# Modulation rows in eight buffers, first norm columns transposed on TensorE, one bias load shared by two queues

### What does this kernel compute?

```python
mod = silu(c) @ w_ada[l] + b_ada[l]            # 6 x 1024 values for the latents
mod_c = silu(c_ctx) @ w_ada[l] + b_ada[l]      # the same for the context
sh1, sc1, gt1, sh2, sc2, gt2 = split(mod, 6)
h = rms(x, n1_g) * (1 + sc1) + sh1             # likewise for the context
q, k, v, ... = h @ w_in[l]                     # heads of three kinds: A, N, R
o_a = gqa(...)                                 # A: 6 heads
o_n = neigh_attn(..., rpb)                     # N: 4 heads, scores + bias from rpb, masked by column
o_r = retention(...)                           # R: 6 heads
x = x + gt1 * (merge(o_a, o_n, o_r) @ w_out[l])
h2 = rms(x, n2_g) * (1 + sc2) + sh2
x = x + gt2 * moe(h2)                          # 16 experts, top 2 in the best group of 4
```

### Which lines change?

The rows of the modulation jobs from 6 on lie in R3 on four groups of partitions (0, 32, 64, 96) in two halves, eight buffers in all; the last small product writes to the same partitions of its bank. GpSimd fetches the bias rows of jobs 6 to 13 at once and stores a row without waiting for it. The first norm's shift and scale columns are transposed on TensorE from the rows of jobs 0 to 3, into PSUM bank 6, and VectorE makes the norm columns from them; before, they were read back from DRAM scratch. The bias rows of layer 1 are fetched half by SyncE, ahead of its weight loads for job 21 and the output projection, half by GpSimd.

```diff
 ADA_BLOCK = tuple(_ada_first)
 N_FIRST = 6
 
-ADA_RUNS = ((6, 14),)
+ADA_BATCH_ENDS = (13, 20, 21, 23)
 
 
 def q_tiles(l):
...
 
             if job < N_FIRST:
                 return Z[0:2, job * HALF:(job + 1) * HALF]
-            if job == 20:
-                return R1[0:2, 1, HALF:]
-            if 16 <= job < 20:
-                row = R3[0:2, 0, :] if job < 18 else R1[0:2, 0, :]
-                return row[:, (job % 2) * HALF:(job % 2 + 1) * HALF]
-            return R3[0:2, 1, (job % 2) * HALF:(job % 2 + 1) * HALF]
+            return R3[ada_at(job):ada_at(job) + 2, 1, (job % 2) * HALF:(job % 2 + 1) * HALF]
+
+        def ada_at(job):
+
+            return 0 if job < N_FIRST else 32 * (job // 2 % 4)
+
+        def rows_known(job):
+
+            last = next(b for b in ADA_BATCH_ENDS if job <= b)
+            return 16 * row_uses(last - (last - job) % 2)
 
         def norm_buf(n):
 
...
                         tile(t, n_ov)
                     eng.nop()
             eng.nop()
+
+        def bias_rows(eng, l, t, signal):
+
+            v = R3[:].rearrange("p a b -> p (a b)").rearrange("p (h t k c) -> p h t k c", h=4, t=2, c=GRID_W)
+            for r in range(2):
+                for h in range(4):
+                    row = (l * 4 + h) * 15 + 7 - (2 * t + r)
+                    eng.dma_start(v[r * GRID_W:(r + 1) * GRID_W, h, t],
+                                  near_d[row:row + 4].rearrange("k q c -> q k c")).then_inc(signal, 16)
 
         block = ctx.enter_context(nc.Block())
 
...
                          g["w_in"][l].rearrange("(p k) c -> p k c", k=KD)[:, :, n * HALF:n * HALF + c])
                 if l == 0:
                     ada(ADA_RET)
+                else:
+                    sp.wait_ge(bias_spread, 32)
+                    sp.wait_ge(proj_mm, PROJ_BEFORE[l] + len(PROJ[l]))
+                    bias_rows(sp, l, 0, in_bias_sp)
                 ada(ADA_MERGE[l])
                 for n in range(N_WOUT):
                     b = WOUT0[l] + n
...
             def ada_total(job):
 
                 pe.wait_ge(ada_kept, job + 1)
-                mm(ps[0:2, ada_bank(job), :], const("parts"), ada_partial(job), start=True, stop=True).then_inc(w_used, 1)
+                mm(ps[ada_at(job):ada_at(job) + 2, ada_bank(job), :], const("parts"), ada_partial(job), start=True, stop=True).then_inc(w_used, 1)
 
             def ada(jobs):
                 for job in jobs:
...
             ada(ADA_START)
             rows_transposed(0)
             rows_transposed(1)
+            pe.wait_ge(ada_ev, ADA_START[-1] + 1)
+            for m in range(2):
+                for k in range(KD):
+                    last = tp(ps[:, 6, (m * KD + k) * 2:(m * KD + k + 1) * 2],
+                              Z[0:2, D * m:D * (m + 1)].rearrange("p (c k) -> p k c", k=KD)[:, k, :], ident[0:2, 0:2])
+            last.then_inc(colT_mm, 1)
             ada(ADA_NORM)
             for l in range(DEPTH):
                 nq = q_tiles(l)
...
                                             in1=rows[2 * s], op0=ALU.mult, op1=ALU.mult))
                 tt(rowbuf[:, n % 2, :], rowbuf[:, n % 2, :], rows[2 * s + 1], ALU.add).then_inc(row_ready, 1)
 
+            def first_norm_cols():
+
+                made = ps[:, 6, 0:4 * KD].rearrange("p (m k s) -> p m s k", m=2, k=KD)
+                dve.wait_ge(colT_mm, 1)
+                dve.wait_ge(in_cols, 16)
+                V.tensor_copy(cols[:, 1:4:2, :], made[:, 0])
+                V.scalar_tensor_tensor(out=cols[:, 0:4:2, :], in0=made[:, 1], scalar=1.0,
+                                       in1=cols[:, 4, :].unsqueeze(1).to_broadcast([P, 2, KD]), op0=ALU.add,
+                                       op1=ALU.mult).then_inc(cols_ready, 1)
+                dve.wait_ge(cols_ready, 1)
+
             def norm_cols(l):
 
-                dve.wait_ge(in_cols, 16 * 5 * (l + 1))
+                dve.wait_ge(in_cols, 16 * 6)
                 V.scalar_tensor_tensor(out=cols[:, 0, :], in0=cols[:, 0, :], scalar=1.0, in1=cols[:, 4, :],
                                        op0=ALU.add, op1=ALU.mult)
                 V.scalar_tensor_tensor(out=cols[:, 2, :], in0=cols[:, 2, :], scalar=1.0, in1=cols[:, 4, :],
...
                 if job < N_FIRST:
                     dve.wait_ge(in_brow_first, 16)
                 else:
-                    dve.wait_ge(in_brow[job % 2], 16 * row_uses(20 - job % 2 if 14 <= job <= 20 else job))
+                    dve.wait_ge(in_brow[job % 2], rows_known(job))
                 dve.wait_ge(w_used, ADA_BLOCK[job] + 1)
-                tt(modrow(job), ps[0:2, ada_bank(job), :], modrow(job), ALU.add).then_inc(ada_ev, 1)
+                tt(modrow(job), ps[ada_at(job):ada_at(job) + 2, ada_bank(job), :], modrow(job), ALU.add).then_inc(ada_ev, 1)
 
             def ada_moved(jobs):
                 for job in jobs:
...
 
             def bias(l):
 
-                dve.wait_ge(in_bias, 16 * 16 * (l + 1))
+                dve.wait_ge(in_bias, 16 * (24 if l else 16))
+                if l:
+                    dve.wait_ge(in_bias_sp, 16 * 8)
                 v = R3[:].rearrange("p a b -> p (a b)").rearrange("p (n k) -> p n k", k=GRID_W)
                 tt(v, v, const("mask").unsqueeze(1).to_broadcast([P, 32, GRID_W]), ALU.add).then_inc(bias_ready, 1)
 
...
                     dve.wait_ge(in_tables, 16)
                     dve.wait_ge(in_const, 16 * N_CONST_LOADS)
                     link(V.tensor_scalar(qk_gain[:, :, 0, :], qk_gain[:, :, 0, :], HD ** -0.5, None, ALU.mult))
+                    first_norm_cols()
                     ada_parts_kept(ADA_NORM[0])
                     ada_biased(ADA_NORM[0])
                     ada_parts_kept(ADA_NORM[1])
-                    norm_cols(0)
                 else:
                     combine(0, (0,))
                     combine(0, (1,))
...
                 l, n = job // N_ADA, job % N_ADA
                 dma(mod_d[l, :, n * HALF:(n + 1) * HALF], modrow(job)).then_inc(mod_out[job % 2], 16)
 
-            def modulation_out(jobs):
-                for job in jobs:
-                    pool.wait_ge(ada_ev, job + 1)
-                    l, n = job // N_ADA, job % N_ADA
-                    dma(mod_d[l, :, n * HALF:(n + 1) * HALF], modrow(job)).then_inc(mod_out[job % 2], 16)
-                    pool.wait_ge(mod_out[job % 2], 16 * row_uses(job))
-                    if any(first <= job and job + 2 < end for first, end in ADA_RUNS):
-                        brow(job + 2)
+            def rows_out_done(last):
+
+                pool.wait_ge(mod_out[last % 2], 16 * row_uses(last))
+                pool.wait_ge(mod_out[1 - last % 2], 16 * row_uses(last - 1))
 
             def norm_cols(l):
 
...
             def gates(l, k):
                 for s in range(2):
                     dma(moe_gate[s] if k else R1[:, s, :], bcast(mod_d[l, s, (3 * k + 2) * D:(3 * k + 3) * D])).then_inc(in_gate, 16)
-
-            def bias(l):
-
-
-                v = R3[:].rearrange("p a b -> p (a b)").rearrange("p (h t k c) -> p h t k c", h=4, t=2, c=GRID_W)
-                for t in range(2):
-                    for r in range(2):
-                        for h in range(4):
-                            row = (l * 4 + h) * 15 + 7 - (2 * t + r)
-                            dma(v[r * GRID_W:(r + 1) * GRID_W, h, t],
-                                near_d[row:row + 4].rearrange("k q c -> q k c")).then_inc(in_bias, 16)
 
             dma(Z[0:2, 0:N_FIRST * HALF], bcast(g["b_ada"][0, 0:N_FIRST * HALF], 2)).then_inc(in_brow_first, 16)
             dma(token[:], g["ids"]).then_inc(in_const, 16)
...
             dma(rpb_pad[:, 48:79], g["na_rpb"].rearrange("l h r c -> (l h r) c")).then_inc(in_rpb, 16)
             pool.wait_ge(in_rpb, 16)
             dma(rpb_d, rpb_pad).then_inc(rpb_out, 16)
+            dma(cols[:, 4, :], g["norm1_g"][0].rearrange("(p k) -> p k", k=KD)).then_inc(in_cols, 16)
             for jobs in (ADA_START, ADA_NORM):
                 a, b = jobs[0] * HALF, (jobs[-1] + 1) * HALF
                 pool.wait_ge(ada_ev, jobs[-1] + 1)
                 dma(mod_d[0, :, a:b], Z[0:2, a:b]).then_inc(mod_out_first, 16)
                 pool.wait_ge(mod_out_first, 16 if jobs == ADA_START else 32)
-                if jobs == ADA_START:
-                    norm_cols(0)
             pool.wait_ge(row_ready, NT)
             pool.wait_ge(in_const, 16 * N_CONST_LOADS)
             pool.wait_ge(rpb_out, 16)
...
                 nq = q_tiles(l)
                 pool.wait_ge(bias_spread, 32)
                 pool.wait_ge(proj_mm, PROJ_BEFORE[l] + len(PROJ[l]))
-                bias(l)
+                for t in range(LT) if l == 0 else (1,):
+                    bias_rows(pool, l, t, in_bias)
 
                 for t in range(OV_MAX[l]):
                     dma(y_d[l].rearrange("(p n) d -> p n d", n=SLOT_T[l])[:, TILES[l] + t, :], g["zeros"]).then_inc(y_zero, 16)
                 pool.wait_ge(score_mm, UNITS_BEFORE[l] + len(UNITS[l]))
```

(16 more changed lines are left out.)

### What does the profiler show before the change?

How to read it: one execution, slowest core, us unless ns; L and a number is a source line. 1 busy time by engine, 2 the same in 40 slices (tenths; PEclk the granted TensorE clock), 3 DMA queues, 4 the chain that set the end, 5 groups by cost and what they waited for, 6 DMA issues and landing times.

```text
span 1362.6 us, 13705 instructions
## 1 busy us (share of the span) xinstructions
PE 1077.2 (79%) x5288; PEld 620.2 (46%) x5288; DVE 498.6 (37%) x1014; ACT 363.9 (27%) x707; POOL 119.0 (9%) x190
## 2 busy tenths in 40 slices
PE   2599999976999699999877279998577687778760
PEld 0178785632455355555332168876334232233220
DVE  2453466654555243333000563475544401000002
ACT  2242227553021033323100452245511001000001
POOL 1100003001101300000000200030000100000001
PEclk9799999988997799999998569998787699899995
DMA  9951328038416999999998832354034499999963
GB/s 326 383 168 62 123 67 290 17 120 309 174 70 258 378 351 357 342 359 354 428 427 334 289 134 71 124 171 155 5 124 165 162 420 428 426 428 428 427 260 123
DMA packets 73607, 341.90 MB, mean 251 GB/s; under 512 B 6420, under 2 KB 8499, under 8 KB 61244
## 3 DMA queue, kind: packets, MB, share of 16 engines
q1 hardware_dynamic: 55712, 284.18, 53.8%
q0 software_dynamic: 16960, 53.88, 11.1%
q10 hardware_dynamic: 864, 2.87, 0.6%
HBM read 326.07 MB, written 24.67 MB: 257 GB/s over the span
## 4 chain that ended last, share of the span: by engine, by line
PE 54%; DMA 23%; DVE 12%; ACT 5%; issue 3%; SPq 2%; POOL 1%; POOLq 0%; DVEq 0%; ACTq 0%
DMA sb_ring<-in_w_exp 17%; PE ps L856 16%; PE ps L789 6%; PE ps L631 5%; PE ps L632 5%; PE ps L633 5%; DVE sb_r L1367 3%; PE ps L576 2%; DVE sb_z L1367 2%; PE ps L697 2%; SPq L493 2%; PE ps L669 1%; DMA sb_ring<-in_w_ada 1%; PE ps L897 1%; PE ps L684 1%
## 5 line engine op out<-in xcount | busy, mean ns | idle before, releaser
L856 PE MATMUL ps<-sb_ring,sb_z 128*64 128x512 f32 (+2 forms) x1216 | 293.0, 614 | 37.6 <-DMA sb_ring<-in_w_exp 33.6
L856 PEld LDWEIGHTS ps<-sb_ring,sb_z 128*64 128x64 f32 (+2 forms) x1216 | 112.2, 143 | 200.9 <-issue 200.4
L631 PE MATMUL ps<-sb_win_hi,sb_h_hi 128*128 128x512 f32 (+3 forms) x368 | 142.9, 388 | 24.2 <-DVE sb_win_lo L1367 22.2
L632 PE MATMUL ps<-sb_win_lo,sb_h_hi 128*128 128x512 f32 (+3 forms) x368 | 141.2, 384 | 0.0
L633 PE MATMUL ps<-sb_win_hi,sb_h_lo 128*128 128x512 f32 (+3 forms) x368 | 140.8, 382 | 0.0
L897 PE MATMUL ps<-sb_ring,sb_r 128*64 128x512 f32 (+1 forms) x480 | 97.0, 675 | 33.6 <-DMA sb_ring<-in_w_exp 33.6
L1367 DVE TENSOR_TENSOR sb_win_lo<-sb_ring,sb_win_hi 128x512 fp32r<-128x512 f32 (+1 forms) x112 | 73.0, 671 | 119.6 <-ACT sb_win_hi L1086 119.6
L1086 ACT ACTIVATE sb_win_hi<-sb_ring 128x512 fp32r<-128x512 f32 (+1 forms) x112 | 66.9, 616 | 143.8 <-PE ps L633 143.7
L1860 DVE COPY sb_z<-ps 128x512 f32<-128x512 f32 x20 | 13.8, 692 | 229.9 <-PE ps L897 219.0
L631 PEld LDWEIGHTS ps<-sb_win_hi,sb_h_hi 128*128 128x128 f32 x368 | 72.6, 197 | 40.9 <-issue 19.4
L789 PE MATMUL ps<-sb_ring,sb_transposed 128*128 128x512 f32 x192 | 88.0, 616 | 3.9 <-ACT sb_transposed L1050 2.7
(11 more groups left out here) (209 smaller groups left out, 1315.1 us busy)
## 6 DMA issues: line engine op xcount, KB each, us to landing
sb_ring<-in_w_exp SPq DMA_DIRECT2D x96, 2048.0 KB, 18.0
sb_ring<-in_w_ada SPq DMA_DIRECT2D x24, 2048.0 KB, 12.4
sb_ring<-in_w_in SPq DMA_DIRECT2D x10, 2048.0 KB, 19.8
y_scratch<-sb_z POOLq DMA_DIRECT2D x20, 512.0 KB, 10.7
sb_ring<-in_w_out SPq DMA_DIRECT2D x4, 2048.0 KB, 10.1
y_scratch<-in_zeros POOLq DMA_DIRECT2D x15, 512.0 KB, 14.9
sb_z<-mod_scratch POOLq DMA_DIRECT2D x10, 512.0 KB, 5.9
sb_ring<-in_w_in SPq DMA_DIRECT2D x2, 1536.0 KB, 6.9
```

The source lines that it names most:

```text
L631: mm(o, x_hi, w_hi[:, lo:hi], start=(k == 0), stop=False)
L632: mm(o, x_hi, w_lo[:, lo:hi], start=False, stop=False)
L856: last = mm(ps[at, m, :], xgT[n % 2][:, k, at], ring[:, blocks[half] % RING, k * F:(k + 1) * F], start=(k == 0), stop=(k == KD - 1))
```

### How long did it take before?

| what | value |
|---|---|
| median of 3 runs | 1366.4 us (1363.89 to 1371.6) |
| the profiled execution: time, span | 1364.36 us, 1362.6 us |
| TensorE busy, mean granted clock | 1077.2 us (79% of the span), 0.900 |
| VectorE, ScalarE, GpSimd busy | 498.6, 363.9, 119.0 us |
| DMA moved, mean rate | 341.90 MB, 251 GB/s |
| shares of the chain of waits | PE 54%, DMA 23%, DVE 12%, ACT 5% |
| layer 1, the score batch of four products at 923.99 us | 1.13 us |
| layer 0's projection: first product | starts at 64.84 us |

### What was expected?

The kernel was taken as a chain of stages in which TensorE stands still for small DMAs; 4.2, 4.6 and 6 us sum to 14.8 us, some to be lost, giving 1353 us, range 1343 to 1363.

### What happened to the run time?

New time over old: 0.9886, so faster.

| | before | changed |
|---|---|---|
| median time, first measurement | 1367.89 us (4 runs) | 1352.12 us (4 runs) |
| ratio, 95% interval | 1 | 0.9886, [0.9861, 0.9911] |
| median time, second measurement | 1365.98 us (7 runs) | 1349.94 us (4 runs) |
| ratio, 95% interval | 1 | 0.988, [0.986, 0.9901] |
| profiled execution: time, span | 1364.36 us, 1362.6 us | 1351.16 us, 1349.3 us |

The account below looks back on a forecast made before the run.

Parts of the forecast that it names:

- three waits of TensorE on small DMAs: At the first norm columns, layer 0's modulation rows and layer 1's bias: each wait counts in full, 14.8 us together.
- First norm columns: Kernel start: VectorE no longer waits 4.63 us for columns through DRAM; scaling starts at 53.6 instead of 57.85, 4.2 us.
- The forecast's other step: Kernel start: the sixteen small transposes cost nearly nothing, before the last two modulation jobs while their weights are landing.
- Modulation rows: Layer 0: VectorE's bias row wait until 321.50 goes, 3.1 to 3.4 us, plus most of a slow batch's 1.5; 4.6 together.
- Layer 1's attention bias: Layer 1: two queues issue eight transfers each, rows land by about 921; 3.30 us idle and slow batches go, together 6.
- three slow batches: Behind layer 1's bias wait: score batches that took 2.08 us take 1.13, three batches, 2.7 us.
- a loss of about 1 to 2 us: Whole kernel: some gain lost to SyncE loads meeting weights and zero fills, and perhaps less clock for a busier TensorE.
- The danger named: Whole kernel: TensorE, idle less often, loses 2% of granted clock, 21 us, ending at 1373 us; chance of slower 0.04.

### Why was the prediction right?

The forecast was 1353 us and 1352.12 was measured. That the two times agree within 1 us is in part luck. The forecast stood on 1366.4 us for the kernel before and so meant 13.4 us less; the two measurements gave 15.8 us less (from 1367.89) and 16.0 (from 1365.98). The gain was forecast 2.4 to 2.6 us too small.

The forecast took three waits of TensorE on small DMAs, each with work behind it, and priced each by its gap, the second and third also by the half-speed batches that followed it. All three waits went, and the kernel gained at each of them. Each was tested, alone or taken out.

**First norm columns: right in kind, too small.** The first norm's scale and shift columns went through DRAM, and VectorE waited for them. The forecast was 4.2 us: VectorE would scale at 53.6 instead of 57.85. With the columns transposed on TensorE the first projection product came at 59.19 us instead of 64.84, 5.65 sooner; taking the transposes out of the finished kernel cost 5.1 us (1349.94 to 1355.04). The term was mis-sized in two places. VectorE went to its scaling right after it had copied the last partial sums, at 52.81, which makes 5.0 us. And ScalarE had begun its half of the scaling at 45.91, while the last weights were landing, so that from VectorE's scaling to the first product it took 6.38 us instead of 6.99. Part of the 5.65 belongs to this one pair of traces, as with the fetched columns the first product starts anywhere from 62.44 to 65.27 us; the medians give 5.1 and, with the transposed columns alone, 5.5 us (1365.69 to 1360.15). The forecast's other step held: the transposes, 1.92 us, are hidden, since the last modulation weights reach TensorE at 48.77, as before (48.81).

**Modulation rows: right.** With two row buffers VectorE waited for a bias row between layer 0's retention heads. The forecast was 4.6 us, 3.1 to 3.4 of gap and 1.5 of slow clock. From the bias add of modulation job 9 to that of job 11 the kernel before took 14.84 us and the changed one 10.20, 4.64 less; with the row buffers alone it took 10.19, and the time went from 1365.69 to 1359.74 us. The batch behind the gap took 1.92 us instead of 3.38. In the four traces with two buffers the stretch takes 14.84 to 16.46 us, in the four with eight 10.19 to 10.20: the gain in this pair of traces is the smallest of them.

**Layer 1's attention bias: right as far as it went, with more behind it.** The sixteen transfers of the attention bias came late and TensorE stood still for them. The forecast was 6.0 us, 3.3 of gap and 2.7 of three slow batches. (Three times the 0.95 us between 2.08 and 1.13 would be 2.85; the third batch lost less, 1.79 us against 1.04.) From the last projection product to the first retention score it took 53.64 us before and 47.63 after, 6.0 less. In the retention stretch behind that another 1.8 us went (44.30 to 42.52), as the granted clock rose from 0.74 to 0.78; 0.9 of them is busy time of TensorE. It goes with the bias: the three kernels in which the bias comes late take 44.30 to 44.36 us there, all those in which it is in time 41.98 to 42.53. The forecast had stopped at the third batch.

Of the way it comes about, the forecast named only half: it ascribed the earlier bias to the shared issue. With the sixteen transfers left to one queue (9.90 us of issue) and only SyncE's weight loads held until the projection ended, the wait went too and the kernel took 1359.19 us against 1365.69. Before, the slowest transfer needed 13.0 us to land, then 7.9. With the transfers shared between two queues, behind the early loads of job 21 and the output projection, the kernel took 1357.83 us; most of the weights had landed by then, and the transfers landed after 3.0 to 3.1 us in the median. So the wait was the sum of a long issue and a slow landing beside weights, and a faster landing was enough to end it. Whether a shorter issue alone would do it is not shown, as the landing was faster too wherever the issue was shared.

With the loads held and one queue the stretch from the last projection product to the first retention score took 49.27 us, not 47.63: a later batch of transposes ran 3.83 us instead of 2.18, at a granted clock of 0.55, with no gap above 0.64 us ahead of it. So not every slow batch goes with the gap.

The Trainium skill says in "DMA: Bandwidth & Descriptors", section "Issuing engines are not separate DMA queues", that transfers issued by several engines run on the same 16 DMA engines and that this saves only the time of issuing. The traces agree for the issue, 9.91 us down to about 5 to 6.

**What was lost again.** The four gains named, 5.65, 4.64, 6.01 and 1.78, make 18.1 us; the changed kernel's lead at the last issue of the output is 15.91. The forecast allowed for a loss of about 1 to 2 us without naming its place. The traces show it in stretches that hold none of the three waits: 0.9 us in layer 0's output projection, 1.5 among its experts, 1.7 in layer 1's projection and 0.9 behind layer 1's output projection, against 2.9 us won between the router and the experts of layer 0. In layer 1's projection it goes with the granted clock, 0.91 over the 126.09 us of before and 0.90 over the 127.76 us after, and 1.4 of the 1.7 us are busy time of TensorE. It goes with none of the parts: of the seven traces with the change or a piece of it, six have 127.75 to 127.78 us there, whichever part is in or out, and one has 129.20. Of the kernel before there is one trace, so whether 126.09 is usual for it stays open. The 0.9 us of layer 0's output projection does go with the row buffers: the four traces that have them take 64.10 to 64.40 us and the four without 63.26 to 63.47. The router stage behind it goes with them the other way, 39.37 to 39.56 us against 40.25 to 41.91. In layer 0's output projection the granted clock is 0.97 in both, and no run tells why the row buffers change these two stretches.

**The danger named did not come.** The forecast feared that a TensorE which is idle less often would be granted 2% less clock. The mean granted clock went from 0.900 to 0.904.

The main cause of the 16 us (1365.98 to 1349.94): TensorE no longer stands still for three small DMAs, 5.65, 4.64 and 7.79 us of lead gained where they had been waited for. About 5 of these 18.1 us are batches behind two of the waits that now run at the full clock (1.5, 2.7 and 0.9 us of busy time); the rest is standing still.

### What carries over to other kernels?

Two of the three gaps of TensorE cost more than their length: 3.10 us of gap came with 1.5 us of slow batch, 3.30 us with 2.7 and more further on. Add the slow batches behind a gap, and look further than the first few. A small transfer that is waited for should be priced as issue plus landing, and the landing depends on what else is queued then; holding back bulk loads that nobody needs yet was worth as much here, within the intervals, as sharing the issue behind loads that had landed (1359.19 and 1357.83 us against 1365.69). Where another engine stands idle during the wait, ask which part of the next stage's work it can do early: ScalarE's early scaling was 0.6 us that the forecast missed at the start.

### What was not expected?

- After the last issue of the output the kernel before runs on for 11.0 us to the end of its span, and so do the four kernels with one part or its substitute (10.3 to 11.0). The three traces with row buffers and shared bias together take 13.6, although the output lands 2.9 us after issue in both. That takes 2.6 us off the lead in the profiled executions (15.9 to 13.3). No run tells why.
- The fetched columns come at different times in kernels whose code up to there is the same: the first projection product starts at 62.44, 62.54, 64.35, 64.84 and 65.27 us in five of them, with the transposed columns at 58.91, 59.19 and 59.21. So the start varies by 2.8 us with the path through DRAM and by 0.3 with the one through TensorE.
- Layer 1's projection, bound by TensorE, takes 126.09, 127.75 to 127.78 (six traces) or 129.20 us, steps of about 1.5 us, with granted clocks of 0.91, 0.90 and 0.89. The Trainium skill says in "TensorE: Matmul & The Clock Gate", section "Part 1: The HAM clock gate", that the clock is gated by how busy the array has been and that the point of change varies from run to run in one kernel. These steps are in line with that. A single trace is therefore good to some 3 us at this length, and a part worth 5 us needs its own stretch compared, not the end.
